# The cached values of the decode rows: NSA values in four steps among the last softmaxes, stick and fox values in half steps on four column strips

**Profile.** One profiled execution on the slowest core, in us unless ns is written; L12 is line 12 of the kernel. 1 busy time (PEld: TensorE's weight loads), 2 busy tenths in 40 slices (PEclk: granted clock), 3 DMA queues, 4 the chain that ended last, 5 costly groups with the idle time before them and its releaser, 6 DMA issues.

```text
span 2633.1 us, 43132 instructions
## 1 busy us (share of the span) xinstructions
PE 2411.0 (92%) x13263; PEld 1900.7 (72%) x13263; DVE 954.8 (36%) x1957; ACT 528.2 (20%) x1338; POOL 654.3 (25%) x588
## 2 busy tenths in 40 slices
PE   7998888778999999999999988877799999999997
PEld 5887444445888888888888764444478888888886
DVE  5106665321324522333141365642123154223423
ACT  1014222223222111110001232222322211111100
POOL 0000222121224343443300002212014243434331
PEclk9999899798999999999999998987999999999999
DMA  4534444171322222322334443425422222222220
GB/s 158 184 101 126 127 119 140 52 218 58 97 96 92 69 84 77 96 67 66 109 135 134 114 121 114 136 77 156 137 96 72 89 83 78 93 68 86 67 88 33
DMA packets 268842, 270.84 MB, mean 103 GB/s; under 512 B 29210, under 2 KB 228114, under 8 KB 268354
## 3 DMA queue, kind: packets, MB, share of 16 engines
q1 hardware_dynamic: 235186, 243.19, 29.8%
q10 hardware_dynamic: 33424, 24.79, 3.1%
HBM read 258.31 MB, written 17.97 MB: 105 GB/s over the span
## 4 chain that ended last, share of the span: by engine, by line
PE 82%; DVE 7%; issue 4%; ACT 2%; DMA 1%; ACTq 1%; POOL 1%; SPq 1%; DVEq 0%; POOLq 0%
PE ps L1116 35%; PE ps L1242 9%; PE ps L646 6%; PE ps L715 5%; PE ps L716 5%; PE ps L826 2%; PE ps L874 2%; PE ps L1011 2%; PE ps L782 2%; PE ps L935 2%; PE ps L681 1%; PE ps L680 1%; PE ps L722 1%; DVE arena L1821 1%; PE ps L895 1%
## 5 line engine op out<-in xcount | busy, mean ns | idle before, releaser
L1116 PE MATMUL ps<-hT,ring 128*128 128x260 f32 x1344 | 306.6, 386 | 5.6 <-DVE hT L1739 5.6
L1116 PEld LDWEIGHTS ps<-hT,ring 128*128 128x128 f32 x1344 | 257.2, 192 | 46.4 <-DVE hT L1739 6.4
L1629 POOL TENSOR_SCALAR ring<-ring,rr,gnat 128x31 f32<-128x31 f32 (+2 forms) x192 | 101.6, 539 | 496.1 <-DVE rr L1869 252.9
L1116 PE MATMUL ps<-hT,units 128*128 128x260 f32 x928 | 213.2, 382 | 0.0
L1116 PEld LDWEIGHTS ps<-hT,units 128*128 128x128 f32 x928 | 176.3, 190 | 27.1
L715 PE MATMUL ps<-hT,ring 128*128 128x260 f32 x640 | 192.6, 382 | 0.0
L716 PE MATMUL ps<-hT,ring 128*128 128x260 f32 x640 | 192.5, 382 | 0.0
L646 PE MATMUL ps<-cst,ring 128*128 128x128 f32 (+1 forms) x704 | 130.3, 300 | 61.8 <-POOL ring L1629 25.1
L646 PEld LDWEIGHTS ps<-cst,ring 128*128 128x128 f32 (+1 forms) x704 | 80.3, 146 | 113.0 <-issue 55.3
L1116 PE MATMUL ps<-arena,units 128*128 128x260 f32 x704 | 158.1, 383 | 0.4 <-DVE arena L2120 0.4
L1116 PEld LDWEIGHTS ps<-arena,units 128*128 128x128 f32 x704 | 133.6, 190 | 21.6 <-issue 1.2
(11 more groups left out here) (341 smaller groups left out, 4376.6 us busy)
## 6 DMA issues: line engine op xcount, KB each, us to landing
ring<-in_w_in SPq DMA_DIRECT2D x22, 2048.0 KB, 8.0
units<-in_cache_fox_kv SPq DMA_DIRECT2D x192, 128.0 KB, 2.2
ring<-in_w_ffn_gate SPq DMA_DIRECT2D x22, 1024.0 KB, 5.4
ring<-in_w_ffn_up SPq DMA_DIRECT2D x22, 1024.0 KB, 8.3
ring<-in_w_ffn_down SPq DMA_DIRECT2D x16, 1408.0 KB, 6.3
units<-in_cache_sb_kv SPq DMA_DIRECT2D x112, 128.0 KB, 2.2
units<-in_cache_nsa_cmp_kv SPq DMA_DIRECT2D x96, 128.0 KB, 2.7
units<-in_cache_nsa_sel_kv SPq DMA_DIRECT2D x192, 64.0 KB, 2.0
```

The lines of the kernel that those rows point to most:

```text
L1116: last = mm(ps[:, bank, 0:H2], w[:, k, :], a[:, k, :], start=first and k == 0, stop=True, skip_group_check=True)
L1629: last = nc.gpsimd.tensor_scalar(p, p, one, gnat[:, i, c:c + 1], ALU.mult, ALU.mult)
```

**Starting point.**

| | before |
|---|---|
| median of 3 runs | 2640.53 us (2633.52 to 2640.77) |
| profiled execution | 2634.89 us, span 2633.1 us |
| TensorE (PE) busy | 2411.0 us, 92% |
| its weight loads (PEld) | 1900.7 us, 72% |
| VectorE (DVE) | 954.8 us, 36% |
| ScalarE (ACT) | 528.2 us, 20% |
| GpSimd (POOL) | 654.3 us, 25% |
| chain that ended last | PE 82%, DVE 7%, issue 4%, ACT 2% |

**Task.**

```python
def nsa_attend(q, pos_q, gates, ck, cv, kvb, k_win, v_win, pos_win):
...
    p_s = masked_softmax(jnp.einsum('btghd,bgtkd->bghtk', qg, k_s).astype(jnp.float32) * scale, s_mask)
    o_s = jnp.einsum('bghtk,bgtkd->btghd', p_s, v_s.astype(jnp.float32))
    p_w = masked_softmax(jnp.einsum('btghd,bsgd->bghts', qg, k_win).astype(jnp.float32) * scale, w_mask)
    o_w = jnp.einsum('bghts,bsgd->btghd', p_w, v_win.astype(jnp.float32))
    g = gates.reshape(B, T, NSA_GROUPS, NSA_HPG, 3)
    o = g[..., 0:1] * o_c + g[..., 1:2] * o_s + g[..., 2:3] * o_w
    return o.reshape(B, T, NSA_W).astype(q.dtype)

def stick_breaking(q, k, v, pos_q, pos_k):
    B, T = q.shape[:2]
    z = jnp.einsum('bthd,bshd->bhts', q, k).astype(jnp.float32) * (HEAD_DIM ** -0.5)
    mask = pos_k[None, :] < pos_q[:, None]
    log_keep = jnp.where(mask, jax.nn.log_sigmoid(-z), 0.0)
    after = lax.cumsum(log_keep, axis=3, reverse=True) - log_keep
    w = jnp.where(mask, jnp.exp(jax.nn.log_sigmoid(z) + after), 0.0)
    o = jnp.einsum('bhts,bshd->bthd', w, v.astype(jnp.float32))
    return o.reshape(B, T, SB_W).astype(q.dtype)

def forgetting_attn(q, k, v, cum_q, cum_k, pos_q, pos_k):
    B, T = q.shape[:2]
    s = (jnp.einsum('bthd,bshd->bhts', q, k).astype(jnp.float32) * (HEAD_DIM ** -0.5)
         + jnp.swapaxes(cum_q, 1, 2)[:, :, :, None] - jnp.swapaxes(cum_k, 1, 2)[:, :, None, :])
    mask = pos_k[None, :] <= pos_q[:, None]
    p = masked_softmax(s, mask)
    o = jnp.einsum('bhts,bshd->bthd', p, v.astype(jnp.float32))
    return o.reshape(B, T, FOX_W).astype(q.dtype)

def sample_mixers(h, c_cmp, c_sel, c_sb, c_fox, c_logf, s_win, page_table,
                  w_in, b_forget, cmp_pos, w_cmp_k, w_cmp_v):
...
    kvb = sel_blocks(pad_rows(jnp.concatenate([past(c_sel), kv_sel], axis=1), l_pad))
    win_all = jnp.concatenate([s_win, kv_win], axis=1)
    o_a = nsa_attend(q_a, pos, g_a, ck, cv, kvb, win_all[:, :, 0], win_all[:, :, 1], pos_w)
    sb_all = jnp.concatenate([past(c_sb), qkv_b[:, :, 1:]], axis=1)
    o_b = stick_breaking(qkv_b[:, :, 0], sb_all[:, :, 0], sb_all[:, :, 1], pos, pos_k)
    fox_all = jnp.concatenate([past(c_fox), qkv_c[:, :, 1:]], axis=1)
    cum = lax.cumsum(jnp.concatenate([past(c_logf).astype(jnp.float32), logf], axis=1), axis=1)
    o_c = forgetting_attn(qkv_c[:, :, 0], fox_all[:, :, 0], fox_all[:, :, 1], cum[:, PAST_LEN:], cum, pos, pos_k)
```

**Change tried.** The NSA values leave `value_s` and get four steps of their own, `value_n(n)`, each for two rows' selected values and two rows' window values; they go to four strips of 32 PSUM partitions in bank 7, and stand between the last steps of the sample rows' softmax (`weigh_s`, `zs` and two transposes). `value_s(b, part)` now does half the pages of a row: the two halves of the fox heads and the two halves of the stick heads go to four strips of one bank. VectorE masks once for each row, and takes the NSA sums out of PSUM in one copy; a constant, `pick`, brings the NSA rows into place in `so`. The order of the loads follows, SyncE's queue issues row 1's stick values too, and ScalarE's queue issues those of row b + 1 at step (b, h) of rows 1 to 6. The logits of the stick branch move from bank 7 to bank 5. The weights of `in_order` for the parts of a stick head (scores, running sums, values) go from 3, 3, 3 to 11, 5, 1: of the 16 steps `value_s`, eleven stood ahead of the first stick head, one behind each of scores and running sums of heads 0 and 1, and one behind the last values. Now seven stand ahead of it, three behind each head's scores, one behind each head's running sums, and one at the end.

```diff
 UNITS = ([("cmp", b, h) for b in range(NS) for h in range(2)] + [("selk", b + 4 * i, 0) for b in range(4) for i in range(2)]
          + [("wink", b + 4 * i, 0) for b in range(4) for i in range(2)]
          + [(k, b, h) for b in range(NS) for h in range(2) for k in ("fxk", "sbk")]
-         + [u for b in range(NS) for u in [("selv", b, 0)] + [(k, b, h) for h in range(2) for k in ("fxv", "sbv")] + [("winv", b, 0)]])
+         + [u for n in range(4) for u in (("selv", 2 * n, 0), ("selv", 2 * n + 1, 0), ("winv", n, 0))]
+         + [(k, b, h) for b in range(NS) for h in range(2) for k in ("fxv", "sbv")])
 NU = len(UNITS)
 USLOTS, OWN_SLOTS = 8, 6
-NKU = UNITS.index(("selv", 0, 0))
 KSTEPS = {"cmp": 2, "selk": 2, "wink": 1, "fxk": 2, "sbk": 2}
 UT = (4, 5, 6, 7, 12, 13, 14, 15)
 NMG, NOUT = 6, 2
...
         dec += [("turn_s", TURN_OF[u, j]) for u, j, s in turns[early:]]
     dec += [("score_s", NSTEP - 1), ("turn_s", TURN_OF[("lf",), 0]), ("news", 2), ("soft", 2), ("zs", 0)]
     n = len(TURNS) - 2
-    n = len(TURNS) - 2
-    val = [("weigh_s", 2), ("zs", 1), ("turn_s", n), ("zs", 2), ("turn_s", n + 1), ("zs", 3)]
+    val = [("value_n", 0), ("weigh_s", 2), ("zs", 1), ("value_n", 1), ("turn_s", n), ("zs", 2), ("value_n", 2), ("turn_s", n + 1), ("zs", 3),
+           ("value_n", 3)]
     val += [("value_s", b, h) for b in range(NS) for h in range(2)]
     parts = [("scores", 0), ("exp", 0), ("weigh", 0)]
     for n, (u, i) in enumerate(ITEMS):
...
     plan = []
     for a, b in ((parts[:cutoff], dec), (parts[cutoff:], val)):
         k = 0
-        weight = [{"stick": 3, "behind": 3, "stick_v": 3, "sp": 0}.get(p[0], 1) for p in a]
+        weight = [{"stick": 11, "behind": 5, "stick_v": 1, "sp": 0}.get(p[0], 1) for p in a]
         for n, p in enumerate(a):
             plan.append(p)
             want = sum(weight[:n + 1]) * len(b) // sum(weight)
...
         SS, PTs, SW, PTw = ar(0, 1025), ar(1028, NPG, 64), ar(1544, 513), ar(2060, 4, 64)
         SF, PTf = ar(2320, 1025), ar(3348, NPG, 32)
         za, zsp, zw = ar(3604, 256), ar(3860, 256), ar(4116, NPG, 32)
-        acc = ar(0, 256)
+        acc, acc_n = ar(0, 256), ar(1544, 512)
         ZS = arena[64:96, 0:1024]
         LFP = ar(4880, 512)[0:NS * NPG]
         KT = [ar(5396, 2, 512), ar(2320, 2, 512)] + [
...
         for n, u in enumerate(UNITS):
             if n < 2 * NS:
                 unit_read.append(("kt_ps", 8 * (n // 4) + 4 + n % 4 + 1))
-            elif n < NKU:
+            elif u[0] in KSTEPS:
                 unit_read.append(("kt_ps", CMPT + TURN_OF[u, KSTEPS[u[0]] - 1] + 1))
             else:
-                unit_read.append((VALUE_SEM[u[0]], 2 * u[1] + (u[2] or u[0] == "winv") + 1))
+                unit_read.append({"selv": ("v_nsa", u[1] // 2 + 1), "winv": ("v_nsa", u[1] + 1), "fxv": ("v_fox", u[1] + 1), "sbv": ("v_sb", u[1] + 1)}[u[0]])
         def weights_in(eng, l, ch):
             n = CHUNKS.index(ch)
...
                     c0 = 0 if kind == "wink" else P
                     free()
                     w = A["state_nsa_win_kv"].rearrange("l b (j p) t h d -> (l b) p j (t h d)", p=P)
-                    dma(slot[:, 0:512].rearrange("p (j c) -> p j c", j=4), w[l * NS + b][:, :, c0:c0 + P]).then_inc(sem, 16)
+                    for k, c in enumerate((b,) if kind == "wink" else (2 * b, 2 * b + 1)):
+                        dma(slot[:, 512 * k:512 * (k + 1)].rearrange("p (j c) -> p j c", j=4), w[l * NS + c][:, :, c0:c0 + P]).then_inc(sem, 16)
                 else:
                     name, c0, cols = {"cmp": ("cache_nsa_cmp_kv", 0, 256), "selk": ("cache_nsa_sel_kv", 0, 128),
                                       "selv": ("cache_nsa_sel_kv", 128, 128), "fxk": ("cache_fox_kv", 0, 256),
...
                 for n in range(RING + 3, BEHIND):
                     load_chunk(l, n)
                 for n in range(OWN_SLOTS, NU):
-                    if UNITS[n][0] != "sbv" or UNITS[n][1] == 0:
+                    if UNITS[n][0] != "sbv" or UNITS[n][1] <= 1:
                         load_unit(l, n)
                 for n in range(BEHIND, NCH):
                     load_chunk(l, n)
...
                     pe.wait_ge(sems["s_ev"], at(pe, "s_ev", l, 4))
                     apart(pe)
                     for j in range(NPG):
-                        last = nc.tensor.transpose(ps[:, 7, j * 32:(j + 1) * 32], ZS[:, j * P:(j + 1) * P], ident[64:96, 64:96])
+                        last = nc.tensor.transpose(ps[:, 5, 256 + j * 32:256 + (j + 1) * 32], ZS[:, j * P:(j + 1) * P], ident[64:96, 64:96])
                     last.then_inc(sems["zt_ps"], 1)
                 elif part == 2:
                     pe.wait_ge(sems["z_sp"], at(pe, "z_sp", l, 1))
...
                         last = mm(ps[:, 5, 0:(NPG - k) * 32], C("nones"), zsp[:, k * 32:256], start=False, stop=True, skip_group_check=True)
                     last.then_inc(sems["zc_ps"], 1)
-            def value_s(l, b, h):
+            def value_n(l, n):
+
+                if n == 0:
+                    pe.wait_ge(sems["kt_ev"], at(pe, "kt_ev", l, CMPT + TURN_OF[("p_win",), 0] + 1))
+                sel = [unit_in(pe, l, ("selv", 2 * n + i, 0)).rearrange("p (j c) -> p j c", j=8) for i in range(2)]
+                win = unit_in(pe, l, ("winv", n, 0)).rearrange("p (i j c) -> p i j c", i=2, j=4)
+                half_b = slice(32 * (n // 2), 32 * (n // 2) + 32)
+                for j in range(6):
+                    for s in range(4):
+                        to = ps[32 * s:32 * (s + 1), 7, n * P:(n + 1) * P]
+                        k = 4 * (s % 2) + j if j < 4 else 2 * (s % 2) + j - 4
+                        p, v = (PTs[:, k, half_b], sel[s // 2][:, k, :]) if j < 4 else (PTw[:, k, half_b], win[:, s // 2, k, :])
+                        last = mm(to, p, v, start=n == 0 and j == 0, stop=True, skip_group_check=True)
+                last.then_inc(sems["v_nsa"], 1)
+
+            def value_s(l, b, part):
                 sk = dict(stop=True, skip_group_check=True)
-                if (b, h) == (0, 0):
+                if (b, part) == (0, 0):
                     pe.wait_ge(sems["kt_ev"], at(pe, "kt_ev", l, CMPT + len(TURNS)))
                     pe.wait_ge(sems["z_w"], at(pe, "z_w", l, 1))
                     mm(ps[:, 6, 0:64], vnew[:, 0, :], DM[:, 0:64], start=True, **sk)
...
                     for f in range(2):
                         mm(ps[:, 6, 64 + f * 16:64 + (f + 1) * 16], vnew[:, 4 + f, :],
                            DM[:, 128:160].rearrange("a (b h) -> a b h", h=4)[:, :, 2 * f:2 * f + 2], start=False, **sk)
-                nsa = ("winv", b, 0) if h else ("selv", b, 0)
-                sn = unit_in(pe, l, nsa).rearrange("p (j c) -> p j c", j=8)
-                sf = unit_in(pe, l, ("fxv", b, h)).rearrange("p (j c) -> p j c", j=4)
-                sb_ = unit_in(pe, l, ("sbv", b, h)).rearrange("p (j c) -> p j c", j=4)
+                cached = [unit_in(pe, l, (k, b, h)).rearrange("p (j c) -> p j c", j=4) for k in ("fxv", "sbv") for h in range(2)]
                 bank = ps[:, 4 + 3 * (b % 2), :]
-                if h == 0 and b >= 2:
+                if (b, part) == (1, 0):
+                    pe.wait_ge(sems["acc_n"], at(pe, "acc_n", l, 1))
+                if part == 0 and b >= 2:
                     pe.wait_ge(sems["acc_up"], at(pe, "acc_up", l, b - 1))
-                half_b = slice(32 * (b // 4), 32 * (b // 4) + 32)
-                pn, rows, each = (PTw, slice(32, 64), 1) if h else (PTs, slice(0, 32), 2)
-                for j in range(4):
-                    fox = mm(bank[64:96, 0:256], PTf[:, 4 * h + j, :], sf[:, j, :], start=h == 0 and j == 0, **sk)
-                    stick = mm(bank[96:128, 0:256], zw[:, 4 * h + j, :], sb_[:, j, :], start=h == 0 and j == 0, **sk)
-                    for i in range(each * j, each * (j + 1)):
-                        sel = mm(bank[rows, 0:P], pn[:, i, half_b], sn[:, i, :], start=i == 0, **sk)
-                fox.then_inc(sems["v_fox"], 1)
-                stick.then_inc(sems["v_sb"], 1)
-                sel.then_inc(sems["v_sel"], 1)
+                for j in (2 * part, 2 * part + 1):
+                    for s in range(4):
+                        p = (PTf, zw)[s // 2][:, 4 * (s % 2) + j, :]
+                        last = mm(bank[32 * s:32 * (s + 1), 0:256], p, cached[s][:, j, :], start=j == 0, **sk)
+                        if j == 3 and s == 1:
+                            last.then_inc(sems["v_fox"], 1)
+                if part:
+                    last.then_inc(sems["v_sb"], 1)
             def attend(l):
                 pe.wait_ge(sems["cum_ev"], at(pe, "cum_ev", l, 1))
...
                 pe.wait_ge(sems["acc_up"], at(pe, "acc_up", l, NS))
                 apart(pe)
                 sk = dict(start=False, stop=True, skip_group_check=True)
-                for c in range(2):
-                    for p in (0, 32):
-                        mm(ps[:, 6, 32 * c:32 * (c + 1)], acc[:, c * P:(c + 1) * P], ident[:, p:p + 32], **sk)
```

(66 more changed lines are left out.)

**Outcome.** Run time went up by 0.64%.

| | before | after |
|---|---|---|
| median | 2639.94 us (2633.52 to 2646.47, 8 runs) | 2656.34 us (2646.65 to 2667.04, 8 runs) |
| span of the profiled execution | 2633.1 us | 2659.2 us |

The ratio is 1.0064, with a 95% interval from 1.0043 to 1.0084: the kernel became slower by 16.4 us in the medians.

What follows compares the result with a forecast made beforehand. The prediction took TensorE's in-order queue beside the prompt's softmax chain, then late stick values, as the bound. Per layer -8 - 4 + 6 - 3 = -9 us, so -18 us over two layers: 2623 us, range 2604 to 2640.

Steps and rivals of the forecast that it cites:

- softmax items: Last softmax items of each layer: 8 us less from shorter value steps, about 4 from earlier loads and fewer issues.
- stick heads 0 and 1: First two stick heads of each layer: three steps follow the scores instead of one, 3 us lost per head, 6 per layer.
- tail: End of each layer's stick phase: the wait for the last stick values goes, about 3 us gained.
- The late values: Stick heads: second woven step needs values issued at 578.40 for 1.94 us; running sums at 584.0 instead of 581.05.
- values landed: Stick head: values issued by ScalarE's queue at 578.40 for 1.94 us land about 2 us later, at 582.3.
- two value steps: Stick head, between landed values and running sums: two half steps at 0.85 us each put the sums at 584.0.
- the forecast's 1.3: NSA steps among the softmaxes: about 1.3 us for each of four.
- the low end of its gain: Softmax items: shorter steps remove 4 to 13 us per layer, with new steps taking up to 20 us at half clock.
- The other side of the forecast: Whole kernel: chain-bound softmax gains only 3 us, late landings outweigh it, a layer loses 6 us: 2652 us.
- late landings: Slower case, stick heads: values landing late cost 6 us at each of two heads per layer.
- The chance of 0.09: Whole kernel: chance given to a slower result, beside 0.72 for faster and 0.19 for within 0.3%.

Runs made afterwards that it cites:

- another run with the same seven: VectorE's softplus sum put ahead of the masks in the changed kernel, TensorE's and ScalarE's order unchanged: 2643.46 us, ratio to before 1.0002.

**Why the prediction was wrong.**

The forecast was 2623 us, a gain of 18; the kernel takes 2656.34 us against 2639.94, ratio 1.0064 (1.0043 to 1.0084). The prediction added up three terms: the last softmax items, the first two stick heads (heads 0 and 1 of four) and the tail behind them. Over both layers they came out as follows; the heads are counted from head 0's first scores to head 1's first running sums, and the tail from there to the first product with the up-projection.

| term, two layers | forecast | in the traces |
|---|---|---|
| softmax items | -24 us | -13.7 us (4.6 and 9.1) |
| stick heads 0 and 1 | +12 us | +37.8 us (19.0 and 18.8) |
| tail | -6 us | -2.7 us (0.8 and 1.9) |
| sum | -18 us | +21.4 us |

The spans of the two traces differ by 26.1 us, the medians by 16.4.

**The main cause.** Behind its scores a stick head takes absolute value, exponential and logarithm on ScalarE, a softplus sum on VectorE and then running sums on TensorE. In heads 0 and 1 of both layers these running sums start 15.4 to 16.0 us after the scores' end, where they started 6.7 to 6.8 us after it before. TensorE meets, ahead of them in its queue, value steps whose last stick values ScalarE's queue issues only behind that head's absolute value, exponential and logarithm. VectorE holds the head's softplus sum behind the mask of the row those steps finish. With both halves of a row's stick values issued one step earlier, and the matmuls' order untouched, the stretch of the first layer that holds the stick heads and the tail (the stick window) fell from 73.20 to 55.20 us (55.00 before) and the kernel took 2638.11 us, ratio to before 0.9988 (0.9969 to 1.0007). With the late issue kept and only VectorE's softplus sum ahead of the masks it took 2643.46 us, 1.0002 (0.9981 to 1.0024).

**The late values: foreseen, but priced at a third.** The prediction saw that the second woven step would meet values issued at the end of the activations, and put the running sums 3 us later in each head. In the first layer they came 8.6 us later in head 0 and 9.3 us in head 1. Counted in head 0, from the end of the scores:

| term | forecast | in the trace after |
|---|---|---|
| values landed | 8.1 us | 9.4 us (579.05) |
| two value steps | 1.7 us | 3.65 us, at clock 0.50 |
| mask and softplus sum on VectorE | none | 0.50 + 1.50 us, about 2.3 with the gaps |

The third row is the step that was left out. The prediction read the wait on TensorE's queue and never looked at the order of VectorE's: there the mask of row 4 stands ahead of the sum that releases the running sums. The second row is a clock: TensorE stood idle for 8.51 us ahead of the steps, and the granted clock was 0.50 in the 6.00 us that followed and 0.60 in the running sums behind them, which took 7.50 us (6.2 us at 0.73 before). With the softplus sum ahead of the masks, so with no pause between the steps and the running sums, these took 5.20 us at 0.88. The two heads of the first layer, 8.6 and 9.3 us later, make up nearly all of the 18.2 us by which its stick window grew.

On the first row, the Trainium skill says in DMA: Bandwidth & Descriptors, under Rules for kernel authors, that transfers issued from several engines interleave on the same 16 DMA engines, so that a second queue saves only time of issue. The trace agrees: with transfers of fox values for the next row issued on SyncE's queue meanwhile, the last of ScalarE's four landed 3.66 us after its issue in head 0 and 4.34 us in head 1, against 1.99 us in the tail of the kernel before, where SyncE's queue issued none. The same section advises to issue early and wait late; here issuing a step earlier took the ratio to the kernel before from 1.0064 to 0.9988.

**The softmax items: right in direction, about half the size.** The prediction wanted 12 us a layer, 8 from shorter steps and 4 from fewer issues and earlier loads. The window fell by 4.6 us in the first layer (113.60 to 109.00) and by 9.1 in the second (117.60 to 108.50). TensorE's busy time in the first fell by only 3.1 us (87.76 to 84.70), while the granted clock fell from 0.82 to 0.77. On the chain that ended last the four NSA steps took 2.71, 1.45, 2.71 and 1.96 us, against the forecast's 1.3. By the prediction's own figures all eleven new steps at half clock come to 22 us and not 20, so that the low end of its gain was 2 us and not 4. The loads did come earlier: SyncE's issues and the transfers, 14.0 us of the chain in the first layer before, are gone from it. But the issues on ScalarE's queue, though five steps in place of ten, grew on the chain from 5.7 to 11.2 us; they stand between the exponentials. The strips themselves work nearly as assumed: a half step took 0.93 us at clock 1.00 (three in 2.8 us, with the values early), against 0.85. In the Trainium skill, TensorEngine Tiling (Array Packing), Overview, promises up to four times the speed where one dimension is at most 32. The trace shows four matmuls of 256 columns begun within 0.02 us of each other (579.17 to 579.19), each 0.63 us at half clock. What the lower clock gives back of this was not tried by itself.

The gain that was forecast did not appear with the loss cured either. In the run that issued the values a step earlier the softmax windows took 112.20 us in both layers, and ScalarE's issues, one more step of them than in the changed kernel, made up 18.6 us of the chain in the first.

**The tail: 0.8 us instead of 3.** From head 1's first running sums to the first up-projection 24.8 us pass, against 25.6 before; in the second layer the gain was 1.9 us.

**The other side of the forecast was the one that came.** The prediction's sentence for a slower kernel, late landings at 6 us a head and a softmax gain of 3 us, gave 2652 us; measured in the first layer were 8.6 and 9.3 us a head, and 4.6. It named the late values, though not VectorE's order or the clock. That its 2652 us lies so near to 2656.34 is in part luck: over two layers the heads lost 37.8 us and not its 24, and the softmax items gave 13.7 and not its 6. The chance of 0.09 was too small for it.

**The form and the weave apart.** With the new form and the old weave the kernel took 2640.54 us, 0.9998 (0.9972 to 1.0025): in the first layer the softmax window was 8.9 us shorter than before and the stick window 6.3 longer, where one step still waited 3.4 us for its stick values and the clock was 0.74 in place of 0.87. With the old form and the new weave it took 2687.5 us, 1.0172 (1.012 to 1.0223): the same kind of wait, up to 8.2 us, and a stick window 13.8 us longer. A further 7.3 us in that kernel's softmax window stay unexplained; TensorE's wait for GpSimd there rose from 1.8 to 8.9 us.

**What to carry to other kernels.**

Work that is to fill a gap must have its data before the gap opens: for each filler find which queue issues its loads, and what stands ahead of that issue. If it is the very work whose latency makes the gap, the filler ends later than the gap. Then read the order of every engine that the filler touches, not only that of the engine with the gap: a filler's cheap follow-up (a 0.5 us mask here) in front of the critical operation puts that operation, too, behind the filler's delay. Here that cost 2.1 to 2.9 us a head in the start of the running sums, and the delay on TensorE's own queue the other 6.5 us.

**What the runs showed of the hardware.**

TensorE's clock made the loss larger than the wait. After 8.51 us of idle time it was granted 0.50, the level of 1.2 GHz, for the next 6.00 us, and the two value steps took 3.65 us; where the values came early, three such steps took 2.8 us at clock 1.00. The running sums behind them took 7.50 us at 0.60 in head 0, but 6.2 us at 0.74 in head 1, the same as in the kernel before (6.2 us at 0.73). Where nothing parted them from the value steps they took 5.20 us at 0.88 and 4.75 us at 0.97. So the wait was paid for twice in the value steps of both heads, and in the running sums of head 0. Fewer steps did not shorten the softmax window either: with ten half steps it took 104.70 us at clock 0.87, with seven 109.00 us at 0.77, and 106.30 us at 0.79 in another run with the same seven.
